# Decoder step on eight cores: key and value blocks rounded straight from the PSUM bank, turned probabilities and mixed memory in other banks

## The chip, the cores and the metric

One Trainium2 chip, all eight of its cores, one program that runs on each of them with its own share of the tokens. The metric is the device time of the slowest core, in microseconds. Engines are TensorE (PE, with its weight loads as PEld), VectorE (DVE), ScalarE (ACT), GpSimd (POOL) and SyncE (SP), which issues nearly all transfers.

## The reference

One layer of a hybrid decoder in fp32, for a prompt of 512 tokens and 8 sequences of 4 sample tokens, model width 2048. The parts around the change:

```python
def _cross_attn(h, k, v, w_q, w_o):                # 4 heads of 512, 256 memory tokens
    q = (h @ w_q).reshape(Bn, L, N_XHEADS, XHEAD_DIM)
    s = jnp.einsum('blhd,bmhd->bhlm', q, k) / math.sqrt(XHEAD_DIM)
    p = jax.nn.softmax(s, axis=-1)
    o = jnp.einsum('bhlm,bmhd->blhd', p, v).reshape(Bn, L, D_MODEL)
    return o @ w_o

def _layer(x, ...):
    # mixing sub-layer: one projection, causal pooling | gated convolution, output projection
    x = x + jnp.concatenate([ya, yb], axis=-1) @ w_out
    x = x + _cross_attn(_rms(x, norm_attn), mem_k, mem_v, w_q, w_o)
    x = x + jnp.square(jax.nn.relu(_rms(x, norm_mlp) @ w_up)) @ w_down
```

For the prompt, k and v are the normed memory times w_k and w_v; for the sample tokens they come from a cache. Outputs are the normed tokens, the prompt's keys and values and the states of the mixing layer.

## The kernel before

**Tokens and weights.** Each core has 64 prompt tokens and 4 sample tokens (T = 68) and reads all the weights, in 240 units of 128 x 2048 elements (1.05 MB), one DMA each (some two), in a fixed order: mix, out, two slices of the memory's own keys and values, q, k, v, o, up, down. They land in a ring of 8 slots (four more are added from the o stage on). SyncE issues the load of unit n when TensorE has used the unit that held its slot, eight units before.

**Precision.** A product in fp32 is made of parts that TensorE takes at its fast fp32 rate: ScalarE rounds each unit in two halves ("high", line 694), VectorE subtracts this from the unit ("low", line 734), and TensorE adds up high x high, high x low and low x high (line 1088). ScalarE and VectorE do that "cut" for unit n while TensorE is some two units behind. The intermediate results (queries, mixed memory, ...) are rounded and subtracted in the same way.

**Cross attention without keys and values.** Instead of multiplying the memory with w_k, the kernel multiplies the queries with the transposed w_k (eight k blocks: four heads in two halves; units 68 to 81) and takes scores against the memory itself; and it mixes the memory by the probabilities and then multiplies with w_v (four v blocks; units 82 to 95). A k block has the 64 tokens twice on its 128 rows: once as product with the queries' high part, once with their low part. ScalarE copies its two PSUM banks into `MAIN_OUT`, TensorE turns them by transposes into two side banks (the "fold", lines 1092 to 1110), and VectorE adds the two halves of the rows up (`add_rows`, line 756) into `FOLDED_SUM`. One unit later, as step `split_k`, ScalarE rounds `FOLDED_SUM` into `QKH` (line 659) and VectorE subtracts into `QKL` (line 734). Two k blocks of each of two heads make a half of the scores of a pair of heads (`scores`, line 1209). After the softmax of a group of rows (three groups: the sample tokens, and two pairs of heads) the probabilities are turned (`turn_probs`, line 1231), copied by ScalarE (line 640), and used to mix the memory (`mem_mix`, line 1242, four parts for a pair; rounded by ScalarE at line 649, subtracted by VectorE at line 873).

**Order.** Every engine has one queue in a fixed order. The table `AFTER` says behind which unit TensorE does each step; ScalarE and VectorE do their share of it `AHEAD` = 2 units later in their own order, behind the cut of that unit (some steps sooner or later, by `ACT_LAG` and `DVE_LAG`). `LAG` holds the distances.

**Banks.** PSUM has eight banks: four for the main products (`M`), two for scores (`C`), two for the side results (`F`). `fills()` numbers the fills of the two side banks in TensorE's order; before each fill, `empty()` makes TensorE wait until the last fill of that bank has been read. Bank 1 gets the second half of every fold, and also each turn of probabilities and each part of the mixed memory. For a k block the wait is on `qk_summed`, VectorE's row sums:

```python
elif stage == "k":
    pe.wait_ge(qk_summed, 2 * b + c + 1)
elif stage == "v":
    pe.wait_ge(o_summed, b + 1)
```

Around the change the order on TensorE is: unit 76, scores (pair 0, half 1), fold of block k4, unit 77, turn of the sample probabilities, turn of pair 0's, unit 78, fold of k5, mix 0.0, unit 79, mix 0.1, unit 80, scores (1, 0), fold of k6, mix 0.2, unit 81, mix 0.3, unit 82, fold of k7, unit 83, unit 84, scores (1, 1), fold of v0, unit 85, turn of pair 1's probabilities, unit 86, mix 1.0, and so on.

Of the kernel before, what the change touches and what calls it, by code (L numbers as in the profile page):

```python
# [24 lines left out]
ALU = mybir.AluOpType  # L25
# [16 lines left out]
CH = 8  # L42
# [54 lines left out]
def own_rows(b):  # L97
# [20 lines left out]
    "fold_k": 1, "split_k": 1, "scores": 3, "softmax": 0, "probs": 1,  # L118
# [44 lines left out]

SAMPLE_ROWS = P // HEADS
# [29 lines left out]
for b in range(2 * HEADS):  # L194
    after(LAST["k", b] + LAG["fold_k"], "fold", ("k", b))
    after(LAST["k", b] + LAG["fold_k"] + LAG["split_k"], "split_k", b)
    if b % 2:
        after(LAST["k", b] + LAG["scores"], "scores", b // 4, b % 4 // 2)
for group, start in enumerate((FIRST["k", 0] + LAG["sample_scores"], LAST["k", 3] + LAG["scores"], LAST["k", 7] + LAG["scores"])):
    after(start + LAG["softmax"], "softmax", group)  # L200
    after(start + LAG["softmax"] + LAG["probs"], "probs", group)
for pair in range(2):
# [3 lines left out]
    if pair == 0:  # L206

        after(start, "turn_probs", SAMPLE)
# [27 lines left out]
def fills():  # L236

    out, count = {}, [0, 0]
# [5 lines left out]
    for what, *args in ORDER:  # L244
# [8 lines left out]
        elif what in ("turn_probs", "mem_mix", "turn_v"):  # L253
            add(1, what, *args)
# [46 lines left out]
def build(nc, weights, mem, w_pool, own, cache_k, cache_v, x_t, params, band, state_pool, state_conv,  # L301
          y_t, kv_out, pool_prompt, conv_prompt, pool_sample, conv_sample):
    ctx = ExitStack()
    with ctx:
# [25 lines left out]
        FOLDED_SUM = new("folded_sum", [P, CH, OWN])  # L330
# [79 lines left out]
        filled = [sem(f"filled_{i}") for i in range(2)]  # L410
# [7 lines left out]
        qk_summed, qk_high, qk_split, o_summed = sem("qk_summed"), sem("qk_high"), sem("qk_split"), sem("o_summed")  # L418
# [59 lines left out]
        with nc.Block() as block:  # L478
# [64 lines left out]
            def _(act):  # L543
# [42 lines left out]
                def part(what, *args):  # L586
# [65 lines left out]
                    elif what == "split_k":  # L652
                        b, = args
                        head, half = key_block(b)
# [63 lines left out]
            def _(dve):  # L718
# [33 lines left out]

                def add_rows(c, ks):

                    rows = turned(F[:, c, :], PK, P).rearrange("p j (a t) -> p j t a", a=2)
                    return dve.tensor_reduce(FOLDED_SUM[:, ks, :], rows, AX.X, ALU.add)  # L756
# [35 lines left out]
                def part(what, *args):  # L792
# [86 lines left out]
                    elif what == "split_k":  # L879
                        b, = args  # L880
                        if b == 0:

                            dve.wait_ge(kv_stored, 32)
                            dve.wait_ge(values_kept, 1)
                        dve.wait_ge(qk_high, b + 1)
                        head, half = key_block(b)
                        ks = slice(CH * half, CH * half + CH)
                        low(QKL[:, ks, head % 2, :], FOLDED_SUM[:, :, :], QKH[:, ks, head % 2, :]).then_inc(qk_split, 1)
                    elif what == "fold":
# [19 lines left out]
                        elif stage == "k":  # L909
                            if b:  # L910

                                dve.wait_ge(qk_split, b)
                            for c in range(2):
# [437 lines left out]
```

## Time and profile before

| | |
|---|---|
| time, median of 3 runs | 836.87 us (835.22 to 842.57) |
| the profiled execution's own time | 845.65 us |
| its span on the slowest core (core 2) | 843.9 us |
| spans of the eight cores | 828.2, 834.0, 843.9, 841.1, 834.7, 834.5, 834.9, 829.5 us |
| mean granted TensorE clock of the cores | 0.97, but 0.938 on core 2 and 0.933 on core 3 |
| busy on core 2 | PE 770.1 us (91%), DVE 657.3 (78%), ACT 560.2 (66%) |
| moved | 261.91 MB, mean 310 GB/s |
| the wait before the second turn of probabilities, on cores 1, 4 and 6 | 3.8 us each, as on core 2 |

All rows below are of core 2. Times in the trace are microseconds from the start of the span. "Idle before" is the time in which an engine did nothing just ahead of an instruction, with the instruction that ended that wait. A row of a timeline merges neighbours of one kind: start, length, engine, line, operation, tiles, shapes, count.

### The profile page before, as it was taken

How to read it: one execution, taken by the hardware profiler on the slowest of the kernel's cores; microseconds unless marked ns; L12 is line 12 of the kernel's file. 1: busy time of each engine (PE TensorE's matmuls, PEld its weight loads, DVE VectorE, ACT ScalarE, POOL GpSimd, SP SyncE). 2: the span in 40 equal slices, each digit the busy share in tenths (PEclk: the TensorE clock that was granted, in tenths of full speed). 3: DMA queues.
4: the chain of work that ended last, by engine and by line, in shares of the span. 5: the costliest groups of instructions: out<-in, count | busy, mean ns of one | idle time of the engine just before them, and what ended most of it. 6: DMA issues, size and time to landing. Idle time of an engine off the chain costs nothing.

```text
span 843.9 us, 9307 instructions; the slowest of 8 cores (828.2 to 843.9 us)
## 1 busy us (share of the span) xinstructions
PE 770.1 (91%) x3562; PEld 487.3 (58%) x3562; DVE 657.3 (78%) x741; ACT 560.2 (66%) x697; POOL 6.2 (1%) x15
## 2 busy tenths in 40 slices
PE   3959999999996978999979999999999999999993
PEld 2536666678554767875645666666666544554452
DVE  6748898988677967689778778888898767787783
ACT  5465767866666756677647667778777565766661
POOL 0000000000000000000000000000000000000000
PEclk9988999999998989888877889999999999999997
DMA  8999999999999866999999999999999999999953
GB/s 261 332 338 336 333 334 337 328 289 337 327 336 331 270 205 190 282 331 343 338 334 332 324 323 332 325 342 333 337 338 338 339 336 335 339 340 337 334 193 26
DMA packets 42092, 261.91 MB, mean 310 GB/s; under 512 B 6385, under 2 KB 11121, under 8 KB 11328
## 3 DMA queue, kind: packets, MB, share of 16 engines
q1 hardware_dynamic: 41472, 258.38, 93.1%
q0 software_dynamic: 576, 2.94, 1.1%
q8 instruction: 28, 0.46, 0.2%
q14 instruction: 16, 0.13, 0.1%
HBM read 260.08 MB, written 1.22 MB: 310 GB/s over the span
## 4 chain that ended last, share of the span: by engine, by line
PE 54%; DMA 28%; DVE 8%; ACT 6%; issue 2%; SPq 0%; DVEq 0%; ACTq 0%
PE main L1088 47%; DMA raw<-weights 14%; DMA more_raw<-weights 8%; DMA raw<-own 6%; DVE low L734 3%; ACT high L694 3%; PE scores L1209 2%; PE side L1242 2%; ACT main_out L576 1%; PE side L1117 1%; DVE mem_mixed L873 1%; PE side L1108 1%; PE scores L1007 1%; ACT mem_mixed L649 1%; DVE folded_sum L756 1%
## 5 line engine op out<-in xcount | busy, mean ns | idle before, releaser
L734 DVE TENSOR_TENSOR low<-raw,high 128x1024 fp32r<-128x1024 f32 x384 | 447.3, 1221 | 110.6 <-ACT high L694 110.2
L694 ACT ACTIVATE high<-raw 128x1024 fp32r<-128x1024 f32 x384 | 380.3, 1052 | 113.6 <-DMA raw<-weights 80.0
L1088 PE MATMUL main<-high,tokens 128*68 128x512 f32 x896 | 255.5, 409 | 3.2 <-issue 3.1
L1088 PEld LDWEIGHTS main<-high,tokens 128*68 128x68 f32 x896 | 128.3, 145 | 87.4 <-issue 4.2
L1088 PE MATMUL main<-high,hidden 128*68 128x512 f32 x512 | 140.2, 395 | 4.1 <-ACT high L694 3.7
L734 DVE TENSOR_TENSOR more_low<-more_raw,high 128x1024 fp32r<-128x1024 f32 x96 | 112.2, 1221 | 15.6 <-ACT high L694 15.5
L694 ACT ACTIVATE high<-more_raw 128x1024 fp32r<-128x1024 f32 x96 | 95.5, 1052 | 28.1 <-DMA more_raw<-weights 19.3
L1088 PE MATMUL main<-low,tokens 128*68 128x512 f32 x344 | 111.5, 406 | 1.1 <-DVE low L734 0.3
L1088 PEld LDWEIGHTS main<-high,hidden 128*68 128x68 f32 x512 | 68.6, 138 | 57.2 <-ACT high L694 10.1
L1088 PEld LDWEIGHTS main<-low,tokens 128*68 128x68 f32 x344 | 48.7, 144 | 36.9 <-DVE low L734 5.5
L576 ACT ACTIVATE main_out<-main 68x512 f32<-68x512 f32 (+2 forms) x52 | 28.0, 586 | 47.9 <-PE main L1088 47.3
L1088 PE MATMUL main<-low,hidden 128*68 128x512 f32 x168 | 53.8, 401 | 1.5
L1088 PE MATMUL main<-high,mix_high 128*70 128x512 f32 (+2 forms) x128 | 43.5, 423 | 12.7 <-ACT high L694 8.6
L1088 PE MATMUL main<-low,mix_high 128*70 128x512 f32 (+2 forms) x128 | 43.0, 419 | 2.3 <-DVE low L734 2.3
L1088 PE MATMUL main<-high,mix_low 128*70 128x512 f32 (+2 forms) x128 | 42.5, 415 | 0.0
L1088 PEld LDWEIGHTS main<-low,hidden 128*68 128x68 f32 x168 | 21.2, 138 | 23.8 <-DVE low L734 13.1
L1088 PE MATMUL main<-more_low,tokens 128*68 128x512 f32 x104 | 34.3, 413 | 0.0
L1088 PEld LDWEIGHTS main<-high,mix_high 128*70 128x70 f32 (+2 forms) x128 | 19.4, 156 | 25.6 <-ACT high L694 9.7
L1088 PE MATMUL main<-more_low,hidden 128*68 128x512 f32 x88 | 28.1, 401 | 1.3 <-DVE more_low L734 0.6
L1088 PEld LDWEIGHTS main<-low,mix_high 128*70 128x70 f32 (+2 forms) x128 | 19.4, 153 | 15.2 <-DVE low L734 3.2
L1088 PEld LDWEIGHTS main<-high,mix_low 128*70 128x70 f32 (+2 forms) x128 | 19.4, 152 | 12.7 <-issue 2.5
L1088 PE MATMUL main<-high,mem_mixed 128*128 128x512 f32 (+1 forms) x64 | 25.1, 403 | 0.9 <-DVE mem_mixed L873 0.9
(153 smaller groups left out, 589.0 us busy)
## 6 DMA issues: line engine op xcount, KB each, us to landing
raw<-weights SPq DMA_DIRECT2D x134, 1024.0 KB, 18.9
raw<-own SPq DMA_DIRECT2D x54, 1024.0 KB, 17.4
more_raw<-weights SPq DMA_DIRECT2D x42, 1024.0 KB, 23.6
more_raw<-own SPq DMA_DIRECT2D x6, 1024.0 KB, 15.2
raw<-own SPq DMA_DIRECT2D x8, 512.0 KB, 10.4
mem_rows<-mem SPq DMA_DIRECT2D x1, 2048.0 KB, 32.4
cached_keys<-cache_k SPq DMA_DIRECT2D x1, 2048.0 KB, 28.0
cached_values<-cache_v POOLq DMA_DIRECT2D x1, 2048.0 KB, 11.8
```

The costliest lines, as they stand in the source:

```text
L576: act.activation(MAIN_OUT[0:rows, c, 0:cols], main_bank(b, c)[0:rows, 0:cols], ACT.Copy).then_inc(copied, 1)
L649: act.activation(PM[pair][:, k, :, 0:OWN], side(what, pair, g)[:, kk * P:kk * P + P].rearrange("p (h t) -> p h t", t=OWN), ACT.Copy, scale ...
L694: act.activation(high_of(n)[:, cols], raw(n)[:, cols], ACT.Copy).then_inc(high_ready, 1)
L734: return dve.tensor_tensor(ins_out, whole, high.bitcast(F32), ALU.subtract)
L756: return dve.tensor_reduce(FOLDED_SUM[:, ks, :], rows, AX.X, ALU.add)
L873: ins = dve.scalar_tensor_tensor(PM[pair][:, k, :, OWN:2 * OWN], side(what, pair, g)[:, kk * P:kk * P + P].rearrange("p (h t) -> p h t", t ...
L1007: ins = pe.matmul(KV_SUMS[n][a], cols, rows, start=k == 0 and x == 0, stop=k == KT - 1 and x == 2)
L1088: ins = pe.matmul(main_bank(b, c)[0:rows, 0:cols], tokens, w[:, kk, cols * c:cols * c + cols], start=start and x == 0, stop=stop and x == ...
L1108: ins = pe.transpose(turned(F[:, c, :], PK, P)[:, x, :], MAIN_OUT[:, c, P * (x - skip):P * (x - skip) + P], ident)
L1117: ins = pe.transpose(out[:, x, :], MAIN_OUT[0:T, c, P * x:P * x + P], ident[0:T, 0:T])
L1209: ins = pe.matmul(SCORES[pair + 1], q[:, k, :, :].rearrange("p h t -> p (h t)"), rows[:, k, :], start=k == 0 and x == 0, stop=k == KT - 1 ...
L1242: ins = pe.matmul(out[:, P * kk:P * kk + P], MEMR[:, mt, P * k:P * k + P], PT[:, pair + 1, mt, :], start=mt == 0, stop=mt == MT - 1)
```

## The change

A k block is no longer summed first. ScalarE rounds the first half of its turned rows straight from the two side banks into `QKH`; VectorE subtracts that from the first half, waits for itself, and adds the second half, into `QKL`. A v block does the same in its one bank. `split_k`, `add_rows`, `FOLDED_SUM` and the two semaphores of the sums go; `FOLDED_REST` holds the rest between subtraction and addition. The rounding and the low part of a k block are done at the place of the former row sums, one unit sooner than `split_k`. TensorE's wait for the side banks is now for the addition (`qk_split`, `o_split`). Behind each unit the folds of k blocks come last. The turn of the sample probabilities moves from unit 77 to unit 73 and goes to the second scores bank (number 3); the turns of the other two and the mixed memory go to the first scores bank (number 2), except every second part of pair 1, which goes to side bank 1.

```diff
-    "fold_k": 1, "split_k": 1, "scores": 3, ...
+    "fold_k": 1, "turn_sample": 3, "scores": 3, ...
...
-    after(LAST["k", b] + LAG["fold_k"] + LAG["split_k"], "split_k", b)
...
+    if group == SAMPLE:
+        after(start + LAG["turn_sample"], "turn_probs", SAMPLE)
...
-    if pair == 0:
-
-        after(start, "turn_probs", SAMPLE)
...
+for waiting in AFTER.values():
+
+    waiting.sort(key=lambda x: x[0] == "fold" and x[1][0] == "k")
...
-        elif what in ("turn_probs", "mem_mix", "turn_v"):
-            add(1, what, *args)
+        elif what == "turn_v":
+            add(1, what)
+        elif what in ("turn_probs", "mem_mix"):
+            add(3 if args == [SAMPLE] else 1 if what == "mem_mix" and args[0] and args[1] % 2 else 2, what, *args)
...
-            return F[:, FILL[key][0], :]
+            bank = FILL[key][0]
+            return F[:, bank, :] if bank < 2 else C[:, bank - 2, :]
...
+        def folded(n, split):
+
+            return F[:, 0:n // PK, :].rearrange("p c (j a t) -> p (c j) a t", a=2, t=OWN)[:, 0:n, split, :]
...
         # ScalarE
-                        act.wait_ge(qk_summed, 2 * b + 2)
-                        if head >= 2:
-
-                            act.wait_ge(scored, half + 1)
-                        act.activation(QKH[:, CH * half:CH * half + CH, head % 2, :], FOLDED_SUM[:, :, :], ACT.Copy).then_inc(qk_high, 1)
+                        elif stage == "k":
+                            head, half = key_block(b)
+                            for c in range(2):
+                                wait_filled(act, "fold", args[0], c)
+                            if head >= 2:
+
+                                act.wait_ge(scored, half + 1)
+                            act.activation(QKH[:, CH * half:CH * half + CH, head % 2, :], folded(CH, 0), ACT.Copy).then_inc(qk_high, 1)
                         elif stage == "v":
-                            act.wait_ge(o_summed, b + 1)
-                            act.activation(XS[:, piece(b), 0, 0:OWN], FOLDED_SUM[:, 0:PK, :], ACT.Copy).then_inc(o_high, 1)
+
+                            wait_filled(act, "fold", args[0], 0)
+                            act.activation(XS[:, piece(b), 0, 0:OWN], folded(PK, 0), ACT.Copy).then_inc(o_high, 1)
...
         # VectorE
-                            for c in range(2):
-                                wait_filled(dve, "fold", args[0], c)
-                                add_rows(c, piece(c)).then_inc(qk_summed, 1)
+                            else:
+
+                                dve.wait_ge(kv_stored, 32)
+                                dve.wait_ge(values_kept, 1)
+                            dve.wait_ge(qk_high, b + 1)
+                            steps.then(low(FOLDED_REST[:, :, :], folded(CH, 0), QKH[:, ks, head % 2, :]))
+                            dve.tensor_tensor(QKL[:, ks, head % 2, :], FOLDED_REST[:, :, :], folded(CH, 1), ALU.add).then_inc(qk_split, 1)
...
         # TensorE
-                            pe.wait_ge(qk_summed, 2 * b + c + 1)
+                            pe.wait_ge(qk_split, b + 1)
                         elif stage == "v":
-                            pe.wait_ge(o_summed, b + 1)
+                            pe.wait_ge(o_split, b + 1)
```

## Rows read from the trace of the kernel before

**Rows 1.** The page's 40 slices (21.1 us each): DMA busy tenths, and rate.

```profile
DMA  8999999999999866999999999999999999999953
GB/s 261 332 338 336 333 334 337 328 289 337 327 336 331 270 205 190 282 331 343 338 334 332 324 323 332 325 342 333 337 338 338 339 336 335 339 340 337 334 193 26
```

**Rows 2.** Busy time by stretches: PE, PEld, DVE, ACT, POOL; then clock, DMA share, GB/s.

```profile
200.00:280.00 80.00, 70.62 (x357) 45.03 (x356) 61.02 (x69) 53.72 (x67) 1.13 (x2) 0.96 1.00 329
280.00:360.00 80.00, 68.71 (x417) 59.32 (x416) 59.91 (x88) 50.10 (x85) 0.55 (x1) 0.91 0.77 233
```

**Rows 3.** Waits of the stretch 280 to 350: total us, times, longest.

```profile
PE side L1242 <- DVE folded_sum L756: 1.8, 2, 1.0
...
PE side L1242 <- DVE mem_mixed L873: 1.1, 2, 0.6
```

**Rows 4.** TensorE in order of time, unit 72 and then units 76 to 78.

```profile
275.38 0.72 PE L1088 MATMUL main<-high,queries 128*128 128x512 f32 x2
...
292.81 0.39 PE L1209 MATMUL scores<-mem_turned_high,queries_by_key_high 128*128 128x256 f32 x1 [0.55 <-DVE queries_by_key_low L734]
...
295.75 1.03 PE L1108 MATMUL side<-par,main_out 128*128 128x128 f32 x8
296.54 0.71 PE L1088 MATMUL main<-high,queries 128*128 128x512 f32 x2
...
298.49 0.38 PE L1231 MATMUL side<-par,probs 128*128 128x128 f32 x2
302.66 0.66 PE L1231 MATMUL side<-par,probs 128*128 128x128 f32 x2 [3.79 <-ACT probs_turned L640]
...
306.53 1.72 PE L1108 MATMUL side<-par,main_out 128*128 128x128 f32 x8
309.04 2.05 PE L1242 MATMUL side<-probs_turned,mem_rows 128*128 128x128 f32 x16 [0.78 <-DVE folded_sum L756]
```

**Rows 5.** ScalarE in order of time: its copy of the first turn.

```profile
302.13 0.39 ACT L640 ACTIVATE probs_turned<-side 128x256 f32<-128x256 f32 x1
```

**Rows 6.** VectorE in order of time: first block's row sums, probabilities, last row maximum.

```profile
267.77 0.69 DVE L756 TENSOR_REDUCE folded_sum<-side 128x256 f32<-128x512 f32 x1 [0.16 <-PE side L1108]
...
299.09 0.35 DVE L837 TENSOR_SCALAR probs<-probs,row_inv 128x256 f32<-128x256 f32 x1
...
342.10 0.42 DVE L831 TENSOR_REDUCE row_max<-scores 128x1 f32<-128x256 f32 x1 [2.38 <-PE scores L1209]
```

**Rows 7.** TensorE in order of time: the last scores and the last turn.

```profile
337.51 0.39 PE L1209 MATMUL scores<-mem_turned_high,queries_by_key_high 128*128 128x256 f32 x1 [1.94 <-DVE queries_by_key_low L734]
...
341.87 1.10 PE L1104 MATMUL side<-probs_turned,v_slice 128*128 128x64 f32 x8
...
346.11 0.44 PE L1231 MATMUL side<-par,probs 128*128 128x128 f32 x2 [1.07 <-DVE probs L837]
```

**Rows 8.** Busy time by short stretches, columns as in the second group.

```profile
304.00:306.00 2.00, 2.00 (x6) 1.61 (x5) 1.28 (x2) 1.63 (x2) 0.00 (x0) 0.50 0.24 102
...
340.00:342.00 2.00, 2.00 (x12) 2.00 (x11) 0.00 (x0) 0.00 (x0) 0.00 (x0) 0.50 0.79 246
```

**Rows 9.** Groups by shape, 258 to 352 us: count | busy us, mean ns | idle before.

```profile
L734 DVE TENSOR_TENSOR low<-raw,high 128x1024 fp32r<-128x1024 f32 x39 | 45.9, 1219 | 4.9 <-ACT high L694 4.8
L694 ACT ACTIVATE high<-raw 128x1024 fp32r<-128x1024 f32 x39 | 38.9, 1056 | 0.4 <-DMA raw<-own 0.4
...
L756 DVE TENSOR_REDUCE folded_sum<-side 128x256 f32<-128x512 f32 x16 | 10.4, 685 | 3.5 <-PE side L1108 3.4
...
L576 ACT ACTIVATE main_out<-main 128x512 f32<-128x512 f32 x16 | 8.7, 598 | 7.8 <-PE main L1088 7.4 <-PE side L1117 0.4
...
L734 DVE TENSOR_TENSOR queries_by_key_low<-folded_sum,queries_by_key_high 128x512 fp32r<-128x512 f32 x8 | 5.5, 689 | 2.2 <-ACT queries_by_key_high L659 2.1
...
L659 ACT ACTIVATE queries_by_key_high<-folded_sum 128x512 fp32r<-128x512 f32 x8 | 5.1, 641 | 1.0 <-DVE folded_sum L756 1.0
...
L734 DVE TENSOR_TENSOR queries<-side,queries 128x256 fp32r<-128x256 f32 x2 | 0.8, 413 | 0.0
```

More of the change, by code:

```diff
@@ L117 @@
     "pool_diff": 1, "pool_map": 3, "conv": 0, "gate": 1, "turn_mem": 3, "sample_scores": 2,
-    "fold_k": 1, "split_k": 1, "scores": 3, "softmax": 0, "probs": 1,
+    "fold_k": 1, "turn_sample": 3, "scores": 3, "softmax": 0, "probs": 1,
     "turn_probs_0": 4, "turn_probs_1": 4, "mem_mix": 1, "fold_v": 1, "sample_out": 1, "sample_turn": 2}
@@ L162 @@
 PROB_SLOTS = 2
+BANKS = 4
 SAMPLE_ROWS = P // HEADS
@@ L236, in fills @@
 def fills():
-    out, count = {}, [0, 0]
+    out, count = {}, [0] * BANKS
     def add(bank, *key):
@@ L329, in build @@
         MAIN_OUT = new("main_out", [P, 2, 512])
-        FOLDED_SUM = new("folded_sum", [P, CH, OWN])
+        FOLDED_REST = new("folded_rest", [P, CH, OWN])
         MEM_COLS = [new(f"mem_{n}", [P, MT]) for n in ("squares", "var", "root", "root_t", "rstd")]
@@ L409, in build @@
         copied = sem("copied")
-        filled = [sem(f"filled_{i}") for i in range(2)]
+        filled = [sem(f"filled_{i}") for i in range(BANKS)]
         tapped = sem("tapped")
@@ L878, in part @@
                         ins.then_inc(pm_split, 1)
[L879 to L888, printed above, removed]
                     elif what == "fold":
@@ L909, in part @@
                         elif stage == "k":
+                            head, half = key_block(b)
+                            ks = slice(CH * half, CH * half + CH)
                             if b:
                                 dve.wait_ge(qk_split, b)
-                            for c in range(2):
-                                wait_filled(dve, "fold", args[0], c)
-                                add_rows(c, piece(c)).then_inc(qk_summed, 1)
-                        elif stage == "v":
-                            wait_filled(dve, "fold", args[0], 0)
-                            if b == 0:
-                                dve.tensor_copy(FOLDED_SUM[:, 0:SLICED, :], turned(F[:, 0, :], PK, P)[:, 0:SLICED, 0:OWN])
-                                rows = turned(F[:, 0, :], PK, P)[:, SLICED:PK, :].rearrange("p j (a t) -> p j t a", a=2)
-                                dve.tensor_reduce(FOLDED_SUM[:, SLICED:PK, :], rows, AX.X, ALU.add).then_inc(o_summed, 1)
-                            else:
-                                add_rows(0, piece(0)).then_inc(o_summed, 1)
-                            dve.wait_ge(o_high, b + 1)
-                            low(XS[:, piece(b), 1, 0:OWN], FOLDED_SUM[:, 0:PK, :], XS[:, piece(b), 0, 0:OWN]).then_inc(o_split, 1)
@@ new lines, in part @@
+                            else:
[4 more added lines that the diff above has]
+                            dve.tensor_tensor(QKL[:, ks, head % 2, :], FOLDED_REST[:, :, :], folded(CH, 1), ALU.add).then_inc(qk_split, 1)
+                        elif stage == "v":
+                            dve.wait_ge(o_high, b + 1)
+                            skip = SLICED if b == 0 else 0
+                            ks = slice(PK * b + skip, PK * b + PK)
+                            steps.then(low(FOLDED_REST[:, skip:PK, :], folded(PK, 0)[:, skip:PK, :], XS[:, ks, 0, 0:OWN]))
+                            if skip:
+                                low(XS[:, 0:skip, 1, 0:OWN], folded(PK, 0)[:, 0:skip, :], XS[:, 0:skip, 0, 0:OWN])
+                            dve.tensor_tensor(XS[:, ks, 1, 0:OWN], FOLDED_REST[:, skip:PK, :], folded(PK, 1)[:, skip:PK, :], ALU.add).then_inc(o_split, 1)
@@ L1231, in part @@
                             ins = pe.transpose(turned(side(what, g), MT, P)[:, mt, :], PROBS[:, g % PROB_SLOTS, P * mt:P * mt + P], ident)
-                        ins.then_inc(filled[1], 1)
+                        ins.then_inc(filled[FILL[what, g][0]], 1)
                     elif what == "mem_mix":
@@ L1243, in part @@
                                                 start=mt == 0, stop=mt == MT - 1)
-                        ins.then_inc(filled[1], 1)
+                        ins.then_inc(filled[FILL[what, pair, g][0]], 1)
                     elif what == "fold":
```

8 lines of the change are left out of this document (1 added, 7 removed).

## The prediction

> **What bounds the kernel now.** I read four views, from the whole to the instruction. First the slices of the span [rows 1]: the DMA row is at nine tenths or more nearly everywhere and the rate near 335 GB/s, but from slice 13 to slice 16 the rate falls to 190 GB/s. So the kernel is paced by its weight stream, except in one place of some 80 us. Then the busy time by stretches [rows 2]: from 200 to 280 us the DMA share is 1.00, and behind 360 us the slices have nine tenths or more up to the 38th [rows 1]; between 280 and 360 us it is 0.77, which leaves 80 x 0.23 = 18 us in which the transfers stood still. That is the stage of the key blocks, the two softmaxes and the first value block, the stage that is changed. A unit of 1.05 MB at 337 GB/s takes 3.1 us; the stream stops when all ring slots are full, since the load of unit n+8 waits until TensorE has used unit n. In this stage, then, a microsecond by which TensorE gets through earlier is a microsecond of the transfers, and as everything behind it is again at the rate of the transfers, it should reach the end. Elsewhere a shorter VectorE or ScalarE instruction is worth nothing.
>
> Third, what TensorE waits for in this stage. The longest wait is 3.79 us, in front of the second of two turns of the probabilities [rows 4]: it needs side bank 1, which the first turn has just filled, and ScalarE empties that bank only at 302.13 us, behind a cut and a copy-out [rows 5], although the probabilities were ready at 299.44 (299.09 + 0.35) [rows 6]. The mixing of the memory waits four times for the same bank, 1.8 us for VectorE's row sums and 1.1 us for its subtraction [rows 3]. The last scores wait 1.94 us for the low part of the last key block [rows 7]. Fourth, the clock: after the long wait the granted clock is 0.50, that is 1.2 GHz of 2.4, and again in the last scores [rows 8].
>
> **The change part by part.** VectorE's work: a key block costs two row sums of 0.685 and a subtraction of 0.69, together 2.06 us [rows 9]. After, it is a subtraction and an addition of 128x512, both with the turned bank as one operand. No row shows that form. From below: 0.69 each, the same width from SBUF; from above: two 256-wide reads of the side bank, 2 x 0.413 = 0.83 [rows 9]. I take 0.69, since the 256-wide bank read (0.413) is where half of a 512-wide SBUF one would be with its fixed part counted once. So 1.38 us instead of 2.06, eight times: 5.4 us of VectorE (at the upper bound 3.2). ScalarE's rounding costs 0.64 from SBUF; from a bank 0.60 for the same width [rows 9]; nothing, or 0.3 us in all. That the bank is read in rows of 64 columns with gaps is so in the 0.413 as well. The value blocks change alike and at half the width. These sums lie beside other work and end no wait by themselves; I count them as nothing. What hides them is that in the stage VectorE is busy for 59.9 of 80 us and ScalarE for 50.1, while TensorE has 68.7 and all the waits below [rows 2]; if that cover went, the bounds of the two bank operations would lie 0.3 us a block apart, 2.2 us in all.
>
> Here a rule speaks against the change. By the Trainium skill (VectorE: DVE Perf Modes, rules for kernel authors) many operations on a matmul result are better made after one copy into SBUF; and its cycle table in the section on the TRN2 errata gives a PSUM source 62 cycles more, by my estimate 0.065 us, or some 1.5 us for the 23 or so VectorE reads of a bank, which by the rule would eat a good quarter of the 5.4 and bring rival (c) nearer. This trace doesn't show the extra: 0.413 us from the side bank for 256 elements and 0.69 from SBUF for 512 lie on one line with 0.27 us per 256.
>
> What counts is the order. The first turn of the probabilities moves from unit 77 to unit 73, into a scores bank; the second has a bank of its own; the mixed memory leaves bank 1; the low part of a key block is ready one unit sooner. The subtraction and the addition are held apart by a wait of VectorE on itself, in which nothing stands. I follow TensorE from 296.54 us, the start of unit 77, to the turn of the last probabilities at 346.11. Before 296.54 my walk along the new order with these durations (a cut is two halves, 2.0 us on ScalarE, 2.35 on VectorE) stays within 0.3 us of the old times: the same scores start at 292.6 instead of 292.81.
>
> (1) The second turn. TensorE is there at 298.5. The probabilities are now behind the key block's subtraction and addition in VectorE's queue, but the row maximum no longer stands behind row sums that wait for a turn. Scores end 295.75 [rows 4]; the maximum, the exponent, ScalarE's rounding, the two VectorE operations and the scaling end at about 299.95. The wait is 1.5 instead of 3.79: 2.3 us gained.
> (2) The clock. Second turn and unit 78 take 302.66 to 306.53, 3.87 us; at full clock a unit takes 1.95 (296.54 to 298.49) and a turn some 0.2 (half of the 0.38 in which two products overlap): 1.7 gained. The fold behind it takes 1.72 against 1.03 for the one at 295.75: 0.7 [rows 4]. Together 2.4, if 1.5 us of waiting doesn't lower the clock; after 1.94 us it did in the scores, so this is the term I trust least.
> (3) The four waits of the mixing, 1.8 + 1.1 = 2.9 [rows 3]. In the walk the bank is released 0.5 to 2 us before TensorE comes to it.
> (4) The last scores: the wait of 1.94, and 337.51 to 341.87, 4.36 us, against 2.94 (292.81 to 295.75) for as many products at full clock: 3.4 [rows 4, 7]. In the walk the low part is done at 326.4 and TensorE comes at 327.0.
> The walk behind (3) and (4), with a unit at 1.95, a mixing part at 1.8 (2.05 less the overlap of its end), a fold at 1.0 and scores at 2.9 [rows 4]: TensorE ends the second turn at 300.4, unit 78 at 302.3, mix 0.0 at 304.1, fold k5 305.1, unit 79 307.0, mix 0.1 308.8, unit 80 310.7, scores 313.6, mix 0.2 315.4, fold k6 316.4, unit 81 318.3, mix 0.3 320.1, unit 82 322.1, fold k7 323.1, unit 83 325.1, unit 84 327.0, scores 329.9, fold v0 331.0, unit 85 332.9, against 345.0 before. VectorE in its own order ends the mixing's subtractions at 306.5, 311.4 and 317.8, each before TensorE needs the bank (307.0, 313.6, 318.3), cut 84 at 325.0, k7's two operations at 326.4, cut 85 at 328.8 and cut 86 at 331.1. The walk gains 12.1; I keep to the smaller sum of terms.
> Sum: 2.3 + 2.4 + 2.9 + 3.4 = 11.0 us by the end of unit 85.
> (5) What is late next: the last probabilities. From the row maximum at 342.10 to their turn at 346.11 it is 4.0 us [rows 6, 7], with an exponent, a table load and the fold of the first value block between. In the new order the maximum comes behind a cut of VectorE at 331.1 and the fold has one operation more, so the turn is at 331.1 + 4.0 + 0.45 = 335.6: 10.5 us sooner than 346.11. If this wait lowers the clock as the one in (2) did, 2.4 of it go again; but the cached values (2 MB, now loaded some 12 us sooner) and the slots already free keep the transfers busy there, so I charge 0.5 of it.
>
> New waits. ScalarE now waits at its own queue head for a turned key block, and behind it stand the next cut and copy-out, for which VectorE and TensorE wait in turn. The worst is the first block: ScalarE stands until the second half is turned, shortly before 267.77 [rows 6], and cuts unit 72 some 4 us later, but TensorE needs it only at 275.38 [rows 4]. The other is the moved turn: ScalarE waits 2 us for it at 283.9 to 285.9, the cut of unit 76 ends on VectorE at 289.8 and TensorE needs it at 290.8. TensorE's next fold now waits for the addition instead of the row sums: 0.5 us at the third block, covered at the others. SyncE's queue is not reordered; GpSimd's load of the cached values comes with the last scores. So 10 us are taken, of the 18 that the transfers stood still. In the profiled execution, 845.65 us, that gives 835.6. That execution is 1.05% above the median, since two of its cores had a clock of 0.93 to 0.94; three cores at 0.97 show the same wait of 3.8 us, so the same 10 us come off the median: 836.87 - 10 = **826.9 us**.
>
> **Rivals.** (a) Half of it: the wait in (1) or (5) lowers the clock each time, 2.4 us each, and some 0.5 us is lost at two or three turns; 10 - 5 gives 832. By the Trainium skill (TensorE: Matmul & The Clock Gate, on the depth-cycling of the PSUM queue) short idle times between groups of products that go round the banks are enough to make the clock swing. For it here: 0.50 after a wait of 1.94 us [rows 7, 8]. Against: little else of the stage is idle then.
> (b) The transfers pace this stage more than I think, so that what TensorE gains it waits for later: 836 to 838. Against: rate and share both show them idle [rows 1, 2].
> (c) Slower. ScalarE's queue head: each rounding now waits for TensorE's turn and the turn for a copy-out that ScalarE makes behind a cut. If the walk's margins at cuts (1 us at unit 76) are overdrawn, TensorE waits for the cut at each of the last five key blocks, some 3.2 us a block: 5 x 3.2 = 16, less the 10 gained: 843. It decides when a block's round through ScalarE and VectorE (two cuts, copy-out, rounding, two operations: about 8 us on VectorE) exceeds TensorE's 9 to 10 us per block with its mixing.
> (d) More: the waits vanish and the last turn is not held either: 14 us, 823.
>
> **How the numbers follow.** Forecast (8 to 12.5 us gained) 0.58; (a) 0.22; (b) 0.08; (c) 0.08; (d) 0.04. The range reaches from 12.5 us and a little gained to no change, 823.5 to 837; left out are (c) and most of (d). About 1% (8.4 us) is what a measurement of this kernel tells from no change: faster by more than that 0.56, within 0.36, slower 0.08.
>
> **What the profile after would show.** DMA share between 280 and 350 us up from 0.77 to about 0.9, and 360 us' work shifted by 10; no wait of 3 us or more at a turn of probabilities; the mixing without waits for the key block's operations; the last scores at full clock at about 327 us; the last turn as the longest wait, 2 to 3 us. Wrong it would be with ScalarE or VectorE at the head of TensorE's waits before the main products, a subtraction from the bank well over 0.69 us, or a gain at 345 us that is gone at 400.

## The result, and the profile after

| | before | after |
|---|---|---|
| median of 10 runs (us) | 838.23 (835.22 to 842.57) | 832.62 (830.74 to 881.56) |
| ratio after : before | | 0.9922 [0.9900, 0.9944] |
| profiled execution, and span of its slowest core (us) | 845.65, core 2 | 832.55, 830.8 (core 3) |
| mean span of the eight cores in that execution (us) | 835.1 | 823.7 |

The kernel is faster by 6.5 us, 0.8%, with an interval that lies wholly under 1: a gain, but one that belongs to "within 1%" by the bound set ahead. Two later repeats of the same kernel gave 9.9 and 9.7 us (below). Ratios here and below leave out the runs in which one half of the chip took longer at a lower clock, such as the two longest after. The three times (832.62, 827.0 and 830.08 us) lie in the range; the first comparison lies 5.7 us over the forecast of 826.9, the first repeat on it (827.0).

The slices of the span after the change, as in [rows 1] (20.8 us each):

```profile
DMA  8999999999999987999999999999999999999961
GB/s 261 323 338 331 339 332 340 332 295 340 317 336 340 291 271 205 321 340 333 336 330 331 334 340 342 331 336 338 337 329 338 337 339 333 333 338 339 338 218 28
```

The hole of four slices has become one of three: 291, 271 and 205 GB/s stand where 270, 205, 190 and 282 stood. Everything behind the seventeenth slice looks as before; the end simply comes sooner. For the stretches and the order I read core 4, whose clock is 0.970 before and 0.973 after; two of the cores before and four after had about 0.94 in the profiled executions, so cores are compared with themselves.

Busy time by stretches on core 4, before and then after (columns as in [rows 2]: PE, PEld, DVE, ACT, POOL; granted clock, DMA share, GB/s):

```profile
280.00:360.00 80.00, 68.69 (x429) 59.23 (x428) 59.64 (x91) 50.56 (x89) 0.55 (x1) 0.96 0.77 250
300.00:320.00 20.00, 17.61 (x113) 15.27 (x111) 12.41 (x19) 9.36 (x18) 0.00 (x0) 0.91 0.48 169
```

```profile
280.00:360.00 80.00, 75.68 (x491) 66.29 (x490) 66.82 (x100) 61.20 (x105) 0.55 (x1) 0.98 0.89 289
300.00:320.00 20.00, 20.00 (x146) 18.57 (x145) 16.01 (x26) 15.21 (x32) 0.00 (x0) 1.00 0.75 246
320.00:340.00 20.00, 17.41 (x111) 15.74 (x110) 15.63 (x24) 13.50 (x22) 0.55 (x1) 0.91 0.93 303
```

The DMA share of the stage goes from 0.77 to 0.89. Between 300 and 320 us, where the long wait stood, TensorE has no gap left and the clock is full; the transfers run at 0.75 instead of 0.48. The one stretch with a lower clock is now 320 to 340 us, and there the share is 0.93: the transfers hardly wait for it.

TensorE's waits on core 4 before, in order of time from 290 to 345 us (start, length, instruction, [wait, for whom]):

```profile
299.12 0.41 PE L1231 MATMUL side<-par,probs 128*128 128x128 f32 x2 [3.79 <-ACT probs_turned L640]
...
304.63 2.05 PE L1242 MATMUL side<-probs_turned,mem_rows 128*128 128x128 f32 x16 [0.78 <-DVE folded_sum L756]
...
309.14 2.05 PE L1242 MATMUL side<-probs_turned,mem_rows 128*128 128x128 f32 x16 [0.59 <-DVE mem_mixed L873]
...
317.88 2.05 PE L1242 MATMUL side<-probs_turned,mem_rows 128*128 128x128 f32 x16 [1.01 <-DVE folded_sum L756]
...
322.32 2.05 PE L1242 MATMUL side<-probs_turned,mem_rows 128*128 128x128 f32 x16 [0.53 <-DVE mem_mixed L873]
...
333.10 0.39 PE L1209 MATMUL scores<-mem_turned_high,queries_by_key_high 128*128 128x256 f32 x1 [1.95 <-DVE queries_by_key_low L734]
...
341.51 0.44 PE L1231 MATMUL side<-par,probs 128*128 128x128 f32 x2 [0.85 <-DVE probs L837]
```

The same engine and core after:

```profile
299.12 0.44 PE L1235 MATMUL scores<-par,probs 128*128 128x128 f32 x2 [1.14 <-DVE probs L846]
...
301.27 1.95 PE L1246 MATMUL scores<-probs_turned,mem_rows 128*128 128x128 f32 x16
...
305.80 1.95 PE L1246 MATMUL scores<-probs_turned,mem_rows 128*128 128x128 f32 x16
...
325.19 0.28 PE L1213 MATMUL scores<-mem_turned_high,queries_by_key_high 128*128 128x256 f32 x1
...
328.02 1.00 PE L1108 MATMUL side<-probs_turned,v_slice 128*128 128x64 f32 x8
...
333.70 0.44 PE L1235 MATMUL scores<-par,probs 128*128 128x128 f32 x2 [2.59 <-DVE probs L846]
```

Seven waits of 9.50 us have become two of 3.73 us. The second turn waits 1.14 us for VectorE's probabilities and no longer for ScalarE's copy of the first. The mixing parts have no bracket. The last scores take 328.02 - 325.19 = 2.83 us at full clock. The stage begins at another time in each execution (core 4 folds its first key block at 262.64 us before and at 266.03 after), so lengths are compared and not times: from that fold to the last turn it is 78.87 and 67.67 us, 11.2 less. From the start of unit 77 (293.00 and 295.88 us) it is 48.51 and 37.82: 10.7 us less, 5.8 of it the waits, and the other 4.9 mostly the clock: its mean on this core from 300 to 340 us is 0.91 before, and 1.00 after up to the last turn. By an estimate, 0.09 of 40 us is 3.6 us.

That lead reaches the transfers. From the records of the transfers, the time at which so many MB had landed (mean of the eight cores, profiled executions):

| MB landed | before (us) | after (us) | difference |
|---|---|---|---|
| 85 | 262.3 | 261.9 | 0.4 |
| 100 | 319.4 | 313.2 | 6.2 |
| 105 | 344.3 | 334.5 | 9.8 |
| 110 | 359.4 | 349.5 | 9.9 |
| 259 | 802.9 | 792.9 | 10.0 |

The lead is there by 105 MB, and nothing takes it back in the 450 us behind.

The new instructions, by shape, core 4, 258 to 352 us, as in [rows 9]:

```profile
L748 DVE TENSOR_TENSOR folded_rest<-side,queries_by_key_high 128x512 f32<-128x512 f32 x8 | 5.5, 687 | 3.8 <-ACT queries_by_key_high L683 3.7
L921 DVE TENSOR_TENSOR queries_by_key_low<-folded_rest,side 128x512 fp32r<-128x512 f32 x8 | 5.5, 687 | 0.3
L683 ACT ACTIVATE queries_by_key_high<-side 128x512 fp32r<-128x512 f32 x8 | 4.8, 603 | 5.0 <-PE side L1112 5.0
```

687 ns from the turned bank against 689 from SBUF, 603 ns on ScalarE against 641. ScalarE waits 5.0 us for turned blocks, three times, and none of it comes out as a wait of TensorE before a main product. The one new wait is small: the fold of the third key block waited 1.13 us for row sums and now waits 1.57 for the addition.

### The profile page after: what moved, and what is told of

Same layout as the page of the kernel before. It is cut to its first block, busy times and chain, and to the rows that moved or that the text cites. A ratio compares the mean times of both kernels' runs of the same rounds, so it can differ in the third digit from the quotient of the medians.

```text
span 830.8 us, 9301 instructions; the slowest of 8 cores (817.7 to 830.8 us)
## 1 busy us (share of the span) xinstructions
PE 766.6 (92%) x3562; PEld 485.1 (58%) x3562; DVE 653.2 (79%) x733; ACT 561.1 (68%) x697; POOL 6.2 (1%) x15
## 4 chain that ended last, share of the span: by engine, by line
PE 58%; DMA 30%; DVE 6%; ACT 4%; issue 2%; SPq 0%; DVEq 0%; ACTq 0%
PE main L1092 49%; DMA raw<-weights 27%; DVE low L748 2%; DMA raw<-own 2%; ACT high L708 2%; PE scores L1246 2%; PE scores L1213 2%; PE side L1112 1%; PE side L1121 1%; PE scores L1011 1%; PE main L1011 1%; ACT main_out L589 1%; PE side L1246 1%; DVE squares_summed L770 1%; ACT mem_turned_high L595 0%
## 5 line engine op out<-in xcount | busy, mean ns | idle before, releaser
L1092 PE MATMUL main<-high,tokens 128*68 128x512 f32 x896 | 251.1, 403 | 3.4 <-issue 3.1
L1092 PEld LDWEIGHTS main<-high,tokens 128*68 128x68 f32 x896 | 125.6, 142 | 86.1 <-issue 5.0
```

The lines of the kernel that those rows point to most:

```text
L1092: ins = pe.matmul(main_bank(b, c)[0:rows, 0:cols], tokens, w[:, kk, cols * c:cols * c + cols], start=start and x == 0, stop=stop and x == ...
```

## The experiments

Each ratio is against runs of the kernel before on the same chip; a gain in us is the median of those runs times the ratio's distance from one.

**The changed kernel again.** Its profile shows 10 us where its times showed 6.5, so it was run again, and once more later with the last experiments.

> The changed kernel once more, to see the eight cores of several executions. The forecast took 10 us off every core, and the transfers' progress in the two traces agrees with that (259 MB have landed 10.0 us sooner in the mean of the cores), but the time of the slowest core fell by 6 us only. Theory A (what differs between the cores eats it: the slowest of eight lies further above their mean than before): the mean of the cores' spans falls by 9 to 11 us, the slowest by 6 to 8. Theory B (the saving itself is 6 us, and the one profile flatters it): mean and slowest both fall by about 6 us.

Measured: 827.0 against 838.69 us, ratio 0.9882 [0.9848, 0.9916]: 9.9 us. The slowest core came 11.2 us sooner on the mean of the runs (837.6 to 826.4) and the mean of all cores 10.9 (832.5 to 821.6). The slowest core moves with the others, so the spread of the cores doesn't eat the lead.

> The changed kernel a third time, with the two kernels beside it. The first comparison gave 0.9922 (0.99 to 0.9944), the second 0.9882 (0.9848 to 0.9916). If the saving is the 10 us that the transfers' progress shows in every trace so far, 0.986 to 0.990 again, and the mean of the eight cores 9 to 11 us below that of before; if it is 6 us, 0.992.

Measured: 830.08 against 839.41, ratio 0.9885 [0.9853, 0.9916]: 9.7 us. The three intervals overlap between 0.9900 and 0.9916. In the first comparison the mean of the cores was 824.8 us, against 821.6 and 822.3 here. The stage doesn't show the reason, in the one execution of each that has a trace: from 85 to 110 MB landed (as in the table) it is 97.1 us before, 87.6 in the first comparison, 87.0 and 88.0 in the repeats. Why the first comparison gave less stays open.

**The two halves.** First the banks alone: row sums and rounding as before, the turns and the mixed memory in the scores banks.

```diff
+BANKS = 4
...
+    if group == SAMPLE:
+        after(start + LAG["turn_sample"], "turn_probs", SAMPLE)
...
-        elif what in ("turn_probs", "mem_mix", "turn_v"):
-            add(1, what, *args)
+        elif what in ("turn_probs", "mem_mix"):
+            add(3 if args == [SAMPLE] else 1 if what == "mem_mix" and args[0] and args[1] % 2 else 2, what, *args)
```

> The kernel before with the other banks alone: turned probabilities and mixed memory in the scores banks and the first turn at unit 73; row sums, one rounding of the sum a unit later, and the order of the folds stay. Theory 1 (the waits for side bank 1 are what is saved): the 3.8 us wait for the second turn goes to some 1 us and the mixing no longer waits, but the last scores still wait for the low part of the last key block; 70% or more of the saving, 5 to 7 us faster than before at the slowest core. Theory 2 (the shorter way of a key block through ScalarE and VectorE is what is saved): at most 2 us faster.

Measured: 833.92 against 838.69, ratio 0.9940 [0.9912, 0.9968]: 5.0 us. TensorE's waits on core 4, columns as above:

```profile
290.34 0.38 PE L1213 MATMUL scores<-mem_turned_high,queries_by_key_high 128*128 128x256 f32 x1 [1.40 <-DVE queries_by_key_low L738]
...
297.13 0.44 PE L1235 MATMUL scores<-par,probs 128*128 128x128 f32 x2 [0.86 <-DVE probs L841]
...
305.77 2.05 PE L1246 MATMUL scores<-probs_turned,mem_rows 128*128 128x128 f32 x16 [1.59 <-DVE mem_mixed L877]
...
317.69 2.05 PE L1246 MATMUL scores<-probs_turned,mem_rows 128*128 128x128 f32 x16 [0.53 <-DVE mem_mixed L877]
...
328.47 0.39 PE L1213 MATMUL scores<-mem_turned_high,queries_by_key_high 128*128 128x256 f32 x1 [2.23 <-DVE queries_by_key_low L738]
...
335.61 0.44 PE L1235 MATMUL scores<-par,probs 128*128 128x128 f32 x2 [1.13 <-DVE probs L841]
```

The turn's long wait has gone here too. But both scores still wait for the low part of a key block, 1.40 and 2.23 us (0.55 at 289.20 us and 1.95 before), and two mixing parts, which were expected to wait no more, wait for VectorE's subtractions, with row sums in the same queue. The waits sum to 7.74 us, and the share of the stage is 0.82:

```profile
280.00:360.00 80.00, 70.34 (x448) 61.18 (x447) 66.13 (x99) 56.68 (x98) 0.55 (x1) 0.98 0.82 270
```

Then the rounding with the old banks: the changed kernel with every turn and mixing part in side bank 1 and the first turn back at unit 77. The folds of key blocks stay behind the mixing part of their unit, as in the changed kernel; before, they stand ahead of it.

```diff
-    if group == SAMPLE:
-        after(start + LAG["turn_sample"], "turn_probs", SAMPLE)
+    if pair == 0:
+        after(start, "turn_probs", SAMPLE)
...
-            add(3 if args == [SAMPLE] else 1 if what == "mem_mix" and args[0] and args[1] % 2 else 2, what, *args)
+            add(1, what, *args)
```

> The changed kernel with the old banks: key and value blocks are rounded straight from the turned bank, but all turns and the mixed memory go through side bank 1 and both turns stand at unit 77. Theory 1 (banks): the wait for the second turn stays near 3.8 us, and the mixing waits longer than before since bank 1 is released by the addition instead of the row sums; no change to 3 us slower than before, the last scores excepted, whose wait of 1.9 us goes. Theory 2 (the shorter way): 5 us or more faster than before.

Measured: 839.41 against 838.69, ratio 0.9981 [0.9956, 1.0006]: 1.6 us, not told from none. TensorE's waits, core 4:

```profile
297.25 0.41 PE L1236 MATMUL side<-par,probs 128*128 128x128 f32 x2 [0.78 <-DVE queries_by_key_low L922]
...
298.87 0.41 PE L1236 MATMUL side<-par,probs 128*128 128x128 f32 x2 [1.21 <-ACT probs_turned L654]
...
306.97 0.66 PE L1113 MATMUL side<-par,main_out 128*128 128x128 f32 x4 [2.02 <-DVE mem_mixed L883]
...
320.92 0.66 PE L1113 MATMUL side<-par,main_out 128*128 128x128 f32 x4 [1.96 <-DVE mem_mixed L883]
...
340.62 0.44 PE L1236 MATMUL side<-par,probs 128*128 128x128 f32 x2 [2.21 <-DVE probs L847]
```

The waits of the scores are gone: the shorter rounding, with the order of the folds that goes with it, does that, and the banks do not. Against the expectation (near 3.8 us) the second turn waits only 1.21 us, in the shared bank, with 0.78 before the first. This goes with a shorter wait of ScalarE for the row maximum, ahead of its copy of the first turn: 2.01 us, and 4.45 before. In the place of these waits folds k5 and k6 wait 2.0 us each for the mixed memory in the shared bank. These two waits need the folds behind the mixing; the shorter rounding with the old banks and the old order of the folds was not run, so 1.6 us may be less than the rounding alone is worth. With two more of 0.38 us that are left out, it is 8.94 us of waits, and the share is 0.77 as before:

```profile
280.00:360.00 80.00, 69.79 (x441) 60.58 (x440) 57.51 (x87) 52.83 (x92) 0.55 (x1) 0.96 0.77 251
```

5.0 and 1.6 are 6.6, not 9.9. In these two runs each half clears waits that remain with the other: 7.74 and 8.94 us remain, 3.73 with both. The waits alone don't give the times, though: the banks take only 1.76 us off their sum of 9.50. The clock is the other part. From 300 to 340 us its mean is 0.90 or 0.91 on all eight cores before; with the banks alone it is 1.00 on core 4 and 0.96 on the seven others, with the old banks 0.96 on core 4. By an estimate, 0.05 of 40 us, or 2 us, comes back through the clock in either.

**Is it the place or the way of the rounding?** With the change the low part comes one unit sooner, and it comes without row sums that VectorE hands to ScalarE. The banks alone were run with the low part one unit sooner and the row sums kept.

```diff
-    "fold_k": 1, "split_k": 1, "turn_sample": 3, "scores": 3, "softmax": 0, "probs": 1,
+    "fold_k": 1, "split_k": 0, "turn_sample": 3, "scores": 3, "softmax": 0, "probs": 1,
...
+for waiting in AFTER.values():
+    waiting.sort(key=lambda x: x[0] == "split_k" or x[0] == "fold" and x[1][0] == "k")
```

> The kernel with the other banks alone, and its rounding and subtraction of a key block's sum one unit sooner, right behind the row sums, where the changed kernel has them; the row sums stay. Banks alone gave 5 us less than before and the changed kernel 10. If the earlier place of the low part makes up the rest (the last scores then wait no more), 8 to 10 us below before. If it is the shorter way, two VectorE operations of 0.69 us instead of 2.06 us and no wait of ScalarE for the sums, 4 to 6 us as with the banks alone, as ScalarE then stands 1.3 us longer at each block.

Measured: 835.1 against 839.41, ratio 0.9956 [0.9933, 0.9978]: 3.7 us, no better than the banks alone. The longest waits, core 5, 270 to 345 us (who, for whom: total us, times, longest):

```profile
ACT queries_by_key_high L668 <- DVE folded_sum L765: 15.3, 7, 2.8
...
DVE queries_by_key_low L743 <- ACT queries_by_key_high L668: 4.9, 7, 0.7
...
PE scores L1240 <- DVE probs L846: 4.4, 2, 3.2
```

ScalarE stands 15.3 us for the row sums, seven times, and VectorE 4.9 us for ScalarE's rounding; with that ahead of them in both queues, a turn waits 3.2 us again, and the scores still wait for the low part, twice, 3.0 us together. So the earlier place, with row sums, is not what the rounding's half is worth. In the changed kernel ScalarE reads the bank itself, and this hand-over is gone. How much is the hand-over and how much the 0.69 us of VectorE a block was not told apart.

**Does the first turn have to move?** The changed kernel with the first turn at unit 77, still in a scores bank of its own.

```diff
-    if group == SAMPLE:
-        after(start + LAG["turn_sample"], "turn_probs", SAMPLE)
+    if pair == 0:
+        after(start, "turn_probs", SAMPLE)
```

> The changed kernel with the first turn back at unit 77, still in its own bank. If a bank of its own is enough, TensorE loses only the 0.2 us of that turn and ScalarE no longer waits 2.3 us for the moved turn: the same time as the changed kernel within 1 us. If moving the turn is what counts, the second turn is late again by 2 us or more, and the time is 2 to 3 us above the changed kernel's.

Measured: 828.32 against 838.69, ratio 0.9879 [0.9857, 0.9901], the same as the changed kernel. Its only waits of TensorE between 293 and 345 us on core 4:

```profile
295.44 0.44 PE L1236 MATMUL scores<-par,probs 128*128 128x128 f32 x2 [0.91 <-DVE probs L847]
...
330.02 0.44 PE L1236 MATMUL scores<-par,probs 128*128 128x128 f32 x2 [2.59 <-DVE probs L847]
```

With banks of their own the second turn waits 0.91 us at the first turn's old place too; the four units by which the first turn is sooner add nothing.

**What a microsecond of TensorE costs, in the stage and outside.** The transposes of each key block's fold were made twice (the second to the same result), and, apart from that, those of the folds of the stage "up", where the transfers have a share of 1.00, three times.

```diff
-                            for x in range(skip, PK):
+                            for x in list(range(skip, PK)) * (2 if stage == "k" else 1):
```

> The changed kernel with every transpose of the key blocks' folds made twice (64 more, about 0.8 us of TensorE for a block, 6.5 us in all; the result is the same). If TensorE's path through this stage still sets when transfers go on, 3 to 6 us slower than the changed kernel, as the waits for the last two turns (1.1 and 2.6 us) and the transfers' own lead absorb some. If after the change the stage is paced by the transfers, the same time within 1 us.

```diff
-                            for x in range(PK):
+                            for x in list(range(PK)) * (3 if stage == "up" else 1):
```

> The changed kernel with every transpose of the up blocks' folds made three times (128 more, about 1.1 us of TensorE for a block, 9 us in all; the result is the same). There the transfers are at a share of 1.00 throughout. If only idle transfers make TensorE's time count, the same time within 1.5 us, or up to 3 us slower where a low clock makes TensorE the later of the two; if TensorE's work counts anywhere, 9 us slower.

Measured, key blocks: 837.42 against 841.88, ratio 0.9943 [0.9909, 0.9978], that is 837.4 us where two other kernels of the changed order had 829.0 and 829.6 in the same comparison; by the ratios it is 7 us lost, by the medians 8. Beside the ratios of the unaltered changed kernel, 0.9882 and 0.9885 in other comparisons, it is 5. "Up": 829.0, ratio 0.9861 [0.9820, 0.9903], nothing lost. The folds' transposes by shape, core 4, 258 to 352 us, of the changed kernel's repeat and then with the key blocks doubled:

```profile
L1112 PE MATMUL side<-par,main_out 128*128 128x128 f32 x70 | 10.2, 290 | 6.7 <-DVE queries L748 5.1 <-DVE queries_by_key_low L921 1.6
```

```profile
L1112 PE MATMUL side<-par,main_out 128*128 128x128 f32 x134 | 18.0, 291 | 6.6 <-DVE queries L748 5.1 <-DVE queries_by_key_low L921 1.5
```

Its busy time by stretches, core 4:

```profile
280.00:360.00 80.00, 76.94 (x524) 68.54 (x526) 65.18 (x97) 61.11 (x103) 0.55 (x1) 1.00 0.84 265
```

18.0 - 10.2 = 7.8 us more of TensorE in this stage cost 5 to 8 us at the end, by what it is set beside, though the clock is full; 3 to 6 were expected. The waits for the two turns take in 1.25 us of it (1.14 and 2.59 have become 0.86 and 1.62). The transfers move 265 GB/s there, where the two repeats of the changed kernel move 289 and 283 on this core, and from 85 to 110 MB they take 91.9 us against 87.0 and 88.0. The transposes of the "up" folds, core 4, 380 to 640 us, in the repeat and then tripled:

```profile
L1121 PE MATMUL side<-par,main_out 68*128 68x68 f32 x80 | 6.8, 226 | 0.8 <-ACT main_out L589 0.8
```

```profile
L1121 PE MATMUL side<-par,main_out 68*128 68x68 f32 x208 | 14.8, 226 | 0.8 <-ACT main_out L589 0.8
```

That is 8.0 us more. In the stretch 420 to 600 us, the repeat and then with the "up" transposes tripled:

```profile
420.00:600.00 180.00, 176.73 (x792) 103.13 (x791) 148.55 (x148) 132.72 (x162) 0.00 (x0) 1.00 1.00 337
```

```profile
420.00:600.00 180.00, 179.38 (x897) 110.76 (x895) 148.06 (x147) 131.69 (x161) 0.00 (x0) 1.00 1.00 337
```

105 more products, and the rate of the transfers stays at 337 GB/s. Most of TensorE's added time reaches the end in the stage with the hole, and none of it beside the full stream.

**The last turn.** Its 2.59 us, and on some cores a low clock behind it, are what is left. The fold of the first value block was put behind the scaling of the probabilities in VectorE's queue, and ScalarE's table load moved to behind the third value block's rounding.

```diff
+for todo in DVE_SHARES:
+    todo.sort(key=lambda x: x == ("fold", ("v", 0)))
...
-                        if g == GROUPS - 1:
-                            load_table(ACT.Abs_reciprocal_sqrt)
...
+                            if b == 2:
+                                load_table(ACT.Abs_reciprocal_sqrt)
```

> The changed kernel with the two things taken away that stand between the last row maximum and the last turn: ScalarE's table load (moved behind the third value block) and VectorE's three operations of the first value block (put behind the scaling of the probabilities). The turn should come about 2 us sooner after the row maximum (4.0 before), and TensorE's wait of 1 to 2.6 us for it go. The transfers' share is 0.93 to 0.95 there, so at most 1 us of it reaches the end: 0 to 1 us faster than the changed kernel. If TensorE's lead counts in full: 2 to 2.6 us faster.

Measured: 829.58 against 841.88, ratio 0.9854 [0.9811, 0.9896], beside 0.9861 for the kernel with the tripled transposes. The last turn on core 4, VectorE, then TensorE, then the stretch around it:

```profile
328.98 0.41 DVE L842 TENSOR_REDUCE row_max<-scores 128x1 f32<-128x256 f32 x1
...
330.41 0.35 DVE L848 TENSOR_SCALAR probs<-probs,row_inv 128x256 f32<-128x256 f32 x1
```

```profile
330.82 0.44 PE L1237 MATMUL scores<-par,probs 128*128 128x128 f32 x2
```

```profile
320.00:340.00 20.00, 19.93 (x136) 17.90 (x135) 18.96 (x31) 15.97 (x28) 0.55 (x1) 1.00 0.96 306
```

From row maximum to turn it is 1.84 us, the wait is gone and the clock full (the third fence), yet the time is that of the changed kernel. With the first turn at unit 77 as well:

> The changed kernel with the first turn back at unit 77 and with the table load and the first value block out of the way of the last turn. If TensorE's lead counts only while the transfers stand still, 0 to 1.5 us below the changed kernel, not to be told from it; if in full, 2 to 3 us below.

Measured: 830.77 against 839.41, ratio 0.9902 [0.9867, 0.9936], not told from the changed kernel's 0.9885 of the same chip. So none of these versions is clearly better than the changed kernel.

## Why the prediction was right, and where it failed

The mechanism held: the transfers idle only in the stage of the key blocks, TensorE sets that stage, and most of its microseconds go through to the end. Two experiments price it (5 to 8 us for 7.8 there, nothing for 8.0 elsewhere), and the table of landed MB shows the lead staying. Rival (b), transfers that pace the stage, falls by the same two. Term by term, on core 4:

- (1) The second turn: 1.5 us of waiting forecast, 1.14 measured.
- (2) The clock, the term trusted least: it stayed at 1.00 from 300 to 320 us. The short wait did not lower it, here or on the five other cores that show it. The page that stood behind rival (a), TensorE: Matmul & The Clock Gate of the Trainium skill (on the depth-cycling of the PSUM queue), has short idle times swing the clock; here 1.14 us did not. The first comparison, at 832.62 us, has the time of rival (a), but not its mechanism, and the repeats gained twice its 5 us.
- (3) The four mixing waits are gone, as forecast.
- (4) The last scores: no wait and 2.83 us, forecast 2.9.
- (5) The last turn waits 2.59 us, forecast about 2.7. The clock did fall behind it, on this core and two others of the six with this wait. The two experiments that take the wait away gained nothing that could be told from none, which agrees with the half microsecond charged for it.
- Together: 10.7 us from unit 77 to the last turn, forecast 10.5 in the same piece of core 2; 9.8 to 10.0 in the transfers, 10 taken. The DMA share of the stage is 0.89, forecast about 0.9. The 0.77 that the forecast set for 280 to 350 us belongs to 280 to 360; from 280 to 350 the share goes from 0.74 to 0.88.
- Costs: a subtraction or addition from the bank 687 ns (0.69 taken), ScalarE 603 (0.60 taken). The cycle table of the Trainium skill (VectorE: DVE Perf Modes, the section on the TRN2 errata), which would add 62 cycles for a PSUM source, isn't borne out here: 687 ns against 689.
- Rival (c), TensorE held by cuts that stand behind ScalarE's queue head: ScalarE does wait there, 5.0 us, and 2.1 us for the moved turn, and TensorE waits for no cut. The margins of the walk held.

**The step that failed** is the one that reads "These sums lie beside other work and end no wait by themselves; I count them as nothing", with "What counts is the order" behind it. The banks and the first turn's place alone are worth 5.0 us. They take away the long wait (the rounding leaves 1.21 of it without them), but as long as the row sums stay, the scores still wait 1.40 and 2.23 us and the mixing 1.59 and 0.53, and the low part one unit sooner, with the folds last, gives 3.7 us, no more. The other half, about 5 us, comes only with the shorter rounding, which saves VectorE 0.69 us a block and takes one hand-over between engines out of the way from a turned block to its low part. The prediction had the gain of the scores in term (4), and put it down to the earlier place. What the rounding would give without the folds' new order stays open.

**The size of the first comparison** was missed too: 6.5 us against 10 taken. The chance of "within 1%", 0.36, covers it; the repeats with 9.9 and 9.7 us bear out the ten, and what made the first one smaller stays open.

## What to carry to other kernels

Look for the stretch in which the stream that sets the pace stands still; only there does an instruction's or a wait's microsecond reach the end, and doubling some harmless work there and elsewhere shows both prices in two runs. Follow a shortened chain to whoever waits at its end before counting its saving as nothing: the sums that went were hidden in VectorE's busy time and yet stood in the way of the scores, and an earlier place in the queue did not help. Two edits that clear waits on the same path needn't add up; 5.0 and 1.6 us made 9.9 together. A run with one half of a change can also make waits of its own, as the folds behind the mixing did in the shared bank, and then it prices that half too low.

## What the runs showed of the hardware

The length of a wait of TensorE does not by itself tell whether the granted clock falls behind it. In the three traces of the changed kernel, a wait of 1.14 to 1.16 us stands before the second turn on twenty cores, and the clock stayed at full behind each. A wait of 2.6 us stands before the last turn on the same twenty cores; behind it the clock fell to 0.50, 1.2 of 2.4 GHz, on eight of them and not on the other twelve. Before the change it fell to 0.50 behind the shorter wait of 1.94 us before the last scores on all eight cores. What decides stays open. In order of time on core 4 in the first comparison, behind the last turn:

```profile
334.21 0.39 PE L1092 MATMUL main<-low,mem_mixed 128*128 128x512 f32 x1
...
334.91 0.43 PE L1092 MATMUL main<-high,mem_mixed 128*128 128x512 f32 x1
335.13 0.63 PE L1092 MATMUL main<-low,mem_mixed 128*128 128x512 f32 x1
```

The turn and the stretch around it on the same core in the first repeat:

```profile
332.35 0.44 PE L1235 MATMUL scores<-par,probs 128*128 128x128 f32 x2 [2.59 <-DVE probs L846]
```

```profile
320.00:340.00 20.00, 17.41 (x120) 15.69 (x119) 16.64 (x25) 15.09 (x24) 0.55 (x1) 1.00 0.96 294
```

Products of one shape behind the wait of 2.59 us go from 0.39 us, as at full clock, to 0.63 in the first; in the repeat the clock of the stretch is 1.00, with the same wait in it. And an operation of VectorE on a bank, read in rows of 64 columns with gaps, took no longer than one on SBUF (687 and 689 ns for 128x512).
